# The first layer's modulation on VectorE, beside projections, in place of TensorE products in the mixer's chunks

**Trace summary.** One profiled execution on the slowest core, in us unless ns is written; L12 is line 12 of the kernel. 1 busy time (PEld: TensorE's weight loads), 2 busy tenths in 40 slices (PEclk: granted clock), 3 DMA queues, 4 the chain that ended last, 5 costly groups with the idle time before them and its releaser, 6 DMA issues. The chain is left out here.

```text
span 3215.6 us, 48970 instructions
## 1 busy us (share of the span) xinstructions
PE 3051.9 (95%) x19734; PEld 2452.5 (76%) x19734; DVE 1807.9 (56%) x2803; ACT 1121.9 (35%) x1719; POOL 549.0 (17%) x413
## 2 busy tenths in 40 slices
PE   7888999999989999999999999999989999899998
PEld 5676766877657888777777888888868888678886
DVE  5644596554246664256873655555477787543332
ACT  4212454542123222354763211111245454432222
POOL 0000021011023441141652100000143232100000
PEclk9999999999999999999999999999989999999999
DMA  3342211223312222211001223333222111222222
GB/s 139 138 147 107 100 42 53 79 79 131 132 39 79 83 101 89 100 41 53 2 2 60 95 76 130 108 94 128 80 87 79 59 61 66 79 79 104 79 90 80
DMA packets 44511, 270.98 MB, mean 84 GB/s; under 512 B 4352, under 2 KB 6912, under 8 KB 28160
## 3 DMA queue, kind: packets, MB, share of 16 engines
q1 hardware_dynamic: 44288, 267.86, 23.6%
HBM read 263.64 MB, written 4.19 MB: 83 GB/s over the span
## 5 line engine op out<-in xcount | busy, mean ns | idle before, releaser
L801 PE MATMUL banks<-normed_high,weights_high 128*128 128x512 f32 (+1 forms) x2168 | 799.5, 378 | 25.8 <-PEq L184 8.3
L801 PE MATMUL banks<-normed_low,weights_high 128*128 128x512 f32 (+1 forms) x2168 | 787.5, 372 | 0.0
L427 ACT ACTIVATE weights_high<-ring 128x1024 fp32r<-128x1024 f32 (+2 forms) x336 | 340.7, 1014 | 1017.9 <-PE banks L801 764.8
L315 DVE TENSOR_TENSOR weights_low<-ring,weights_high 128x1024 fp32r<-128x1024 f32 (+2 forms) x281 | 329.4, 1172 | 547.1 <-ACTq L429 532.0
L801 PEld LDWEIGHTS banks<-normed_high,weights_high 128*128 128x128 f32 x2168 | 410.6, 189 | 118.7 <-issue 24.7
L801 PE MATMUL banks<-normed_high,weights_low 128*128 128x512 f32 (+1 forms) x2168 | 498.7, 372 | 1.1 <-DVEq L449 1.1
L801 PEld LDWEIGHTS banks<-normed_low,weights_high 128*128 128x128 f32 x2168 | 410.6, 189 | 80.7 <-issue 4.6
L801 PEld LDWEIGHTS banks<-normed_high,weights_low 128*128 128x128 f32 x2168 | 379.4, 189 | 79.4 <-DVEq L449 1.5
L735 POOL TENSOR_TENSOR latent_total<-latent_total,latent_square 128x512 f32<-128x512 f32 x42 | 62.9, 1498 | 1192.4 <-ACTq L714 1192.4
L801 PE MATMUL banks<-ffn_hidden_high,weights_high 128*128 128x512 f32 (+1 forms) x704 | 251.3, 367 | 0.0
L801 PE MATMUL banks<-ffn_hidden_low,weights_high 128*128 128x512 f32 (+1 forms) x704 | 250.7, 366 | 0.0
(11 more groups left out here) (658 smaller groups left out, 4864.7 us busy)
## 6 DMA issues: line engine op xcount, KB each, us to landing
ring<-in_ffn_up SPq DMA_DIRECT2D x22, 2048.0 KB, 7.9
ring<-in_ada SPq DMA_DIRECT2D x24, 1024.0 KB, 5.0
ada_weights<-in_ada_late SPq DMA_DIRECT2D x96, 256.0 KB, 2.7
ring<-in_hgrn SPq DMA_DIRECT2D x16, 1536.0 KB, 6.3
ring<-in_ffn_down SPq DMA_DIRECT2D x16, 1408.0 KB, 6.0
ring<-in_gates SPq DMA_DIRECT2D x6, 2048.0 KB, 8.1
ring<-in_wo SPq DMA_DIRECT2D x6, 2048.0 KB, 8.2
ring<-in_ffn_up2a SPq DMA_DIRECT2D x4, 2048.0 KB, 7.9
```

Source lines behind the costliest of these rows:

```text
L315: e.eng.tensor_tensor(out, x, hi.bitcast(F32), ALU.subtract).then_inc(e.sem, e.tick())
L427: e.eng.activation(self.by_k(k.WH), self.source(), ACT.Copy).then_inc(e.sem, e.tick())
L801: mm = pe.matmul(ps[:, 0:y.shape[-1]], w, y, start=(kk == 0 and n == 0), stop=(kk == kt - 1 and n == len(every) - 1))
```

**Old kernel.**

| what | value |
|---|---|
| time, median of 3 runs | 3213.58 us (3212.67 to 3215.63) |
| profiled execution, its own time | 3217.36 us |
| its span | 3215.6 us |
| granted TensorE clock, mean | 0.983 of full |
| PE busy | 3051.9 us, 95% |
| VectorE (DVE) busy | 1807.9 us, 56% |
| ScalarE (ACT) busy | 1121.9 us, 35% |
| DMA, mean | 84 GB/s |

**Reference program.**

```python
# second block, layer i of 2; d is 1024, ada_w[i] is 1024 x 6144
mod_l = silu(c) @ ada_w[i] + ada_b[i]
mod_c = silu(c_ctx) @ ada_w[i] + ada_b[i]
sh1, sc1, gt1, sh2, sc2, gt2 = split(mod, 6)     # for each of the two
# first block, in this order
x = x + merged @ w_out                # merged: three mixers, rwkv7_mix the first of them
x = x + cross_attention(rms_norm(x), mem_n, wq, wkv, wo)
x = x + conv_ffn(rms_norm(x), w_up, w_down)
```

**Modification.** Layer 0's modulation leaves the chunk loop: its window of silu(c) copies, its products, the turning of its rows and its loads go, and the ring's next slots are loaded ahead as in other stages. The class that made layer 1's modulation now serves both layers. It takes layer 0 in two halves: 48 pieces beside the key, value, query and output projections of the cross attention (1 to 4 behind each tile), and 48 beside the down projection (8 behind each of its first six tiles). A hook `h` runs behind tile `h` on each engine; TensorE adds each finished pair of blocks over partitions, four products, at the hooks in `adds`.

```diff
-class LateModulation:
+class Modulation:
+    def __init__(self, k, stack, layer, first, blocks, depth, pieces, adds, keeps, turns):
...
     def load(self, sp, h):
+        for n in self.due(h):
+            if n >= self.depth:
+                sp.wait_ge(self.taken.sem, self.taken.at(n - self.depth + 1))
+            sp.dma_start(self.weights[:, n % self.depth, :],
+                         self.k.dram["ada"][self.layer, 2 * self.first + n // DT, n % DT]).then_inc(...)
+    def accumulate(self, e, n, a):
+        i, t = divmod(n, DT)
+        w, c, out = self.weights[:, n % self.depth, :], self.k.silu_c[:, 2 * t + a:2 * t + a + 1], self.sums[:, i % 2, a, :]
+        if t == 0:
+            e.eng.tensor_scalar(out, w, c, None, ALU.mult).then_inc(e.sem, e.tick())
+        else:
+            e.eng.scalar_tensor_tensor(out, w, c, out, ALU.mult, ALU.add).then_inc(e.sem, e.tick())
...
     def by_vector(self, e, h):
+        for n in self.due(h):
+            self.wait_piece(e, n)
             for a in range(2):
+                self.accumulate(e, n, a)
             v.wait_ge(e.sem, e.now())
             v.sem_inc(self.taken.sem, 1)
...
     def by_tensor(self, pe, h):
+        if h in self.adds:
+            m = self.adds[h]
+            pe.wait_ge(self.taken.sem, self.taken.at(2 * DT * (m + 1)))
...
 def rwkv_chunks
                     if prep:
-                        modulate(i, 0)
                         pe.wait_ge(*vector("n", i))
...
-                        modulate(i, 1)
                         pe.wait_ge(*vector("n4", i))
...
-                        modulate(i, 2)
                         for f, F in (("32", F32T), ("64", F64T)):
...
 def cross_attention(k):
+        early = Modulation(k, s0, layer=0, first=0, blocks=3, depth=4,
+                           pieces=[1] * 8 + [4, 4] + [3, 3, 3, 3, 2, 2, 0, 0] + [3, 3, 3, 3, 2, 2],
+                           adds={10: 0, 16: 1, 24: 2}, keeps=(17, 24), turns=25)
...
-            linear(k, "wk", ...)
+            linear(k, "wk", ..., aside=early.beside(DT))
...            # likewise wv (2 hooks), wq (8), wo (8)
 def conv_ffn(k):
+        rest = Modulation(k, s, layer=0, first=3, blocks=3, depth=4, pieces=[8] * 6, adds={2: 0, 4: 1, 6: 2}, keeps=(6,), turns=7)
-        residual_linear(k, "ffn_down", U.operand(LAT), kt=FT, tiles=1, arrive=hidden_ready, ahead=2, sums=[
+        residual_linear(k, "ffn_down", U.operand(LAT), kt=FT, tiles=1, arrive=hidden_ready, ahead=2, aside=rest.beside(DT), sums=[
```

More of the change, by code:

```diff
@@ L38 @@
 ADA_WIDE = 512
-ADA_QUADS = ADA_TILES * P // (8 * ADA_WIDE)
-ADA_GROUPS = ADA_QUADS * DT
-LATE_BLOCKS = ADA_TILES * P // (2 * ADA_WIDE)
+ADA_BLOCKS = ADA_TILES * P // (2 * ADA_WIDE)
 VECS = [("norm_mix", 8), ("mu", 16), ("w0", 4), ("a0", 4), ("k_k", 4), ("k_a", 4), ("r_k", 4),
@@ L1046, in first_block, with residual_linear @@
     conv_ffn(k)
-def residual_linear(k, section, rhs, kt=DT, tiles=4, sums=(), reload=False, arrive=None, ahead=0, norms=()):
+def residual_linear(k, section, rhs, kt=DT, tiles=4, sums=(), reload=False, arrive=None, ahead=0, norms=(), aside=None):
     merged = k.count("merges_parted")
@@ L1066, in residual_linear @@
     linear(k, section, [rhs], add, kt=kt, tiles=tiles, sums=sums, fetch=fetch if reload else None,
-           arrive=merged_tile if reload else arrive, ahead=ahead, norms=norms)
+           arrive=merged_tile if reload else arrive, ahead=ahead, norms=norms, aside=aside)
 def at(buf, t, a=None, b=None):
@@ L1164, in rwkv @@
         with ExitStack() as s1:
-            CW = k.sb("silu_c_window", [P, DT, ADA_QUADS, 32], s1)
-            rwkv_inputs(k, PR, A, G, KK, LD, GKD, CW, Y, norm_of)
-            rwkv_chunks(k, PR, A, KK, LD, Y, CW)
+            rwkv_inputs(k, PR, A, G, KK, LD, GKD, Y, norm_of)
+            rwkv_chunks(k, PR, A, KK, LD, Y)
         k.begin_row()
@@ L1180, in modulation_gains @@
     e.eng.wait_ge(e.sem, e.now())
-class LateModulation:
-    FIRST, PERIOD = 2, 10
-    def __init__(self, k, stack):
-        self.k = k
+class Modulation:
+    def __init__(self, k, stack, layer, first, blocks, depth, pieces, adds, keeps, turns):
+        self.k, self.layer, self.first, self.blocks, self.depth = k, layer, first, blocks, depth
+        self.adds, self.keeps, self.turns = adds, keeps, turns
         self.sums = k.sb("ada_sums", [P, 2, 2, ADA_WIDE], stack)
-        self.weights = k.sb("ada_weights", [P, 2, ADA_WIDE], stack)
+        self.weights = k.sb("ada_weights", [P, depth, ADA_WIDE], stack)
         self.one_column = k.sb("one_column", [P, 63], stack)
-        self.loaded = [self.begun(f"ada_loaded_{x}", 8 * DT * LATE_BLOCKS) for x in range(2)]
-        self.taken, self.summed = self.begun("ada_used", DT * LATE_BLOCKS), self.begun("operands_ready", LATE_BLOCKS // 2)
-        self.added, self.kept = self.begun("products_ready", LATE_BLOCKS // 2), self.begun("ada_moved", 1)
+        self.rows = k.sb("ada_rows", [P, ADA_WIDE], stack)[:] if len(keeps) > 1 else self.sums[:, 0, 0, :]
+        total = 2 * DT * blocks
+        self.pieces, n = [], 0
+        for c in pieces:
+            self.pieces.append(range(n, n + c))
+            n += c
+        assert n == total, (n, total)
+        self.loaded = [self.begun(f"ada_loaded_{x}", 16 * (total // depth)) for x in range(depth)]
+        self.taken = self.begun("ada_used", total)
+        self.added, self.kept = self.begun("ada_added", blocks), self.begun("ada_moved", len(keeps))
         self.turned = self.begun("turns_ready", 1)
         self.hook = 0
-        self.last = self.FIRST + self.PERIOD * (LATE_BLOCKS // 2 - 1) + 7
     def begun(self, name, n):
@@ L1204, in begun, with due, wait_piece @@
         return own
-    def pieces(self, h):
-        m, x = divmod(h - self.FIRST, self.PERIOD)
-        return range(16 * m + 2 * x, 16 * m + 2 * x + 2) if h >= self.FIRST and m < LATE_BLOCKS // 2 and x < 8 else ()
+    def due(self, h):
+        return self.pieces[h] if h < len(self.pieces) else ()
     def load(self, sp, h):
[L1213 to L1216, removed]
+        for n in self.due(h):
+            if n >= self.depth:
+                sp.wait_ge(self.taken.sem, self.taken.at(n - self.depth + 1))
+            sp.dma_start(self.weights[:, n % self.depth, :],
+                         self.k.dram["ada"][self.layer, 2 * self.first + n // DT, n % DT]).then_inc(self.loaded[n % self.depth].sem, 16)
+    def accumulate(self, e, n, a):
[5 more added lines that the diff above has]
+            e.eng.scalar_tensor_tensor(out, w, c, out, ALU.mult, ALU.add).then_inc(e.sem, e.tick())
+    def wait_piece(self, e, n):
+        loaded = self.loaded[n % self.depth]
+        e.eng.wait_ge(loaded.sem, loaded.at(16 * (n // self.depth + 1)))
+        if n // DT >= 2 and n % DT == 0:
+            e.eng.wait_ge(self.added.sem, self.added.at(n // DT // 2))
     def by_vector(self, e, h):
@@ L1224, in by_vector @@
             v.wait_ge(e.sem, e.now())
[L1225 to L1229, removed]
-            for a in range(2):
[L1231 to L1235, removed]
+        for n in self.due(h):
+            self.wait_piece(e, n)
+            for a in range(2):
+                self.accumulate(e, n, a)
             v.wait_ge(e.sem, e.now())
             v.sem_inc(self.taken.sem, 1)
[L1238 to L1244, removed]
+        if h in self.keeps:
+            x = self.keeps.index(h)
+            v.wait_ge(self.added.sem, self.added.at(sum(y <= h for y in self.adds)))
+            if x == 0:
+                v.tensor_copy(self.rows, k.PS[7]).then_inc(self.kept.sem, 1)
+            else:
+                v.tensor_tensor(self.rows, self.rows, k.PS[7], ALU.add).then_inc(self.kept.sem, 1)
+        if h == self.turns:
             v.wait_ge(self.turned.sem, self.turned.at(1))
-            nw = LATE_BLOCKS // 2
-            mod = k.MOD[:, 6 * DT:12 * DT].rearrange("p (w r h) a -> p h r a w", r=2, h=4)
-            bias = k.vec("ada_b", 6 * DT, 6 * DT).rearrange("p (w r h a) -> p h r a w", r=2, h=4, a=1)
+            nw, base = self.blocks, 6 * DT * self.layer + DT * self.first
+            mod = k.MOD[:, base:base + DT * nw].rearrange("p (w r h) a -> p h r a w", r=2, h=4)
+            bias = k.vec("ada_b", base, DT * nw).rearrange("p (w r h a) -> p h r a w", r=2, h=4, a=1)
             for x in range(4):
@@ L1254, in by_vector @@
             v.wait_ge(e.sem, e.now())
-            modulation_gains(k, e, 1)
+            if self.first + self.blocks == ADA_BLOCKS // 2:
+                modulation_gains(k, e, self.layer)
+                if self.layer == 0:
+                    v.tensor_tensor(k.MOD[:, 8:16, 1], k.MOD[:, 8:16, 1], k.vec("norm_final", 0, DT), ALU.mult).then_inc(e.sem, e.tick())
+                    v.wait_ge(e.sem, e.now())
     def by_tensor(self, pe, h):
         k = self.k
-        m, x = divmod(h - self.FIRST, self.PERIOD)
-        if h >= self.FIRST and m < LATE_BLOCKS // 2 and x == 9:
-            pe.wait_ge(self.summed.sem, self.summed.at(m + 1))
+        if h in self.adds:
```

(63 more changed lines are left out.)

**Estimate beforehand.** The prediction took TensorE to bound the kernel nearly everywhere, alternating with VectorE in the mixer's chunks. Its terms, -8 + 16 + 32 + 5 = +45 us, gave about 3258 us, 80% range 3234 to 3284.

**Outcome.** The kernel now needs 2.1% more time.

The kernel with the change takes 3281.59 us (3279.79 to 3283.29, 5 runs) against 3213.58 us before: slower by 68.0 us, ratio 1.021 with a 95% interval of 1.0199 to 1.0222.

The account below looks back on a forecast made before the run.

Parts of the forecast that it names:

- the three costs: Predicted additions to the time: 16 us in cross attention, 32 us in the down projection, 5 us for a lowered clock.
- The chunks give back 8 us: Mixer chunks: removing modulation products gains some 6 us over eight chunks, plus an estimated 2 us for turning the rows.
- Cross attention, 16 us: Cross attention: 8 us waiting for sixteen pieces behind the first query tile, about 8 more for longer tiles and additions.
- The other 8 us: Cross attention: about 8 us where three pieces, eviction and low part exceed the 5.60 us tile, and for additions.
- Down projection, six waits of 5.4 us, 32 us: Down projection: eight pieces behind each of six evictions delay the second weight piece's low part; TensorE idles 32 us.
- 5 us for a lowered clock: After TensorE's idle gaps a lowered clock could add some more time; 5 us allowed.
- The strongest way to the other side: Low parts are ready early enough, only the gain is left, time 3206 us; faster was given 0.07.

**Why the prediction was right, and where its terms were off.**

The forecast was 3258 us with a range of 3234 to 3284; 3281.59 us lies in it, 2.4 us below its upper end. The mechanism was right, but each of the three costs came out above its term, and that the range still held them is partly luck. The main cause of the outcome is the one that it named: VectorE works in program order, and a run of eight modulation pieces behind each eviction of the down projection held back the low part of the next weight piece. TensorE waited 37.7 us for it in six waits, and that stage grew by 52.9 of the 67.5 us that the kernel had lost by the end of the first block. With the same pieces spread between the low parts, no such wait was left, the stage fell from 160.73 to 125.89 us, and the kernel took 3246.15 us.

Point by point:

- *The chunks give back 8 us, since the removed products stood in TensorE's waits for VectorE.* Right in kind, a little low: the wait behind the third group of products in a chunk grew from 0.60 to 1.60 us when its 1.06 us went, 9.4 us were gained by the end of the mixers with the change, and a kernel without any modulation of the first layer took 3203.30 us, 12.9 us below the 3216.15 us of the kernel before in the same runs (10.3 us below the 3213.58 us of the first runs).
- *Cross attention, 16 us.* Too small: its projections grew by 24.7 us in the trace (14.7 with the keys, values and queries, 10.1 with the output). The wait of 8 us behind the first query tile came as forecast, 8.0 us. The other 8 us, for VectorE's longer tiles and TensorE's additions of finished sums, were too few: the restart behind that wait, at a granted clock of 0.50, and the first addition cost 3.8 us, the later query tiles 2.8 us, and the output projection 10.1 us, 6.7 us of it in waits for sums and low parts. And taking the long wait away did not help: with those pieces moved ahead of VectorE's idle wait for the query weights, TensorE's waits for sums fell from 12.2 to 4.0 us, but the kernel took 3281.64 us, the same. There the moved sums waited for their own loads and held the low part of the query weights back to 826.55 us from 820.91 us, and the attention behind the queries ran at a granted clock of 0.86 and not 0.94 and took 4.0 us longer.
- *Down projection, six waits of 5.4 us, 32 us.* The mechanism was right and the term low: the waits were 5.5 to 6.8 us. The run was priced at 0.749 us an operation; fourteen took 12.63 us, 0.90 us each. The long ones, up to 1.79 us, fell beside the additions of squares on GpSimd; in the stage's first tile, where GpSimd did nothing, none took more than 0.76 us.
- *5 us for a lowered clock.* This is the term that was mis-sized most for its size. The down projection ran at 0.87 of the full clock where it had 1.00. Of its 52.9 us, 37.7 are waits and about 3 are TensorE's three additions there (1.0 us each by the timeline), which the sum did not price; the remaining 12 us are the slow products behind each wait, eight of which took 3.78 and not 2.03 us.
- *The strongest way to the other side, low parts ready early enough.* It did not come: the low part stood 14 us behind the eviction.

What stays open: the 24.7 us of the cross attention were not taken apart by runs beyond that one wait, and of the 18.1 us that the spread order leaves in the down projection, the amount of VectorE's work, the waits for the additions (5.4 us) and those for high parts behind late weight loads (5.1 us) were not separated. What lowers the clock in the attention was not tried.

**What to carry to other kernels.**

A free share of an engine's time is not room for any order of work: price a filler by the longest run that may stand in front of the next thing the bounding engine needs, and break it up between those things. In this kernel the order alone was worth 35 us of the 68 that the change cost. If such a run makes TensorE stand still, add the slow products behind each wait to the wait; here that was a further third.

**What the runs showed of the hardware that was not expected.**

- VectorE's operations on two SBUF tensors grew long beside GpSimd's additions. Six of the same sums took 4.54 us beside the queries, where GpSimd did nothing (0 us busy from 849 to 855 us), and 5.82 us beside the output projection, where it adds squares (2.83 us busy from 950 to 957 us); single ones reached 1.85 us against a median of 0.75 us. The two rows, with the change:

```profile
849.60 4.54 DVE L1225 SCALAR_TENSOR_TENSOR ada_sums<-ada_weights,silu_c,ada_sums 128x512 f32<-128x512 f32 x6
...
950.82 5.82 DVE L1225 SCALAR_TENSOR_TENSOR ada_sums<-ada_weights,silu_c,ada_sums 128x512 f32<-128x512 f32 x6
```

  The Trainium skill says so in "SBUF — State Buffer", section "Who interferes with whom": a VectorE instruction with two SBUF inputs contends with a GpSimd instruction that reads SBUF. The trace agrees; no run here took GpSimd's additions away.
- The same attention stage, with the same instructions, took 57.9 to 62.4 us in the six kernels, at granted clocks from 0.94 down to 0.86: in one run 4.0 of the 4.75 us won just ahead of this sparse stage were lost in it.
